# One of three first gathers moved behind the last tile's logits, in the serial stretch before the experts

### What is the reference?

```python
h = x + (merged @ w_o)                        # D_MODEL = 1024
xf = rmsnorm(h, norm2_w)
logits = xf @ w_router + b_router             # 32 experts
top_val, top_idx = lax.top_k(logits, 4)
gate = jax.nn.softmax(top_val, axis=-1)
# per expert e, for the tokens that chose it:
gl = jnp.minimum(xblk @ w_gate[e] + b_gate[e], 7.0)
ul = jnp.clip(xblk @ w_up[e] + b_up[e], -7.0, 7.0)
y  = ((ul + 1.0) * (gl * jax.nn.sigmoid(1.702 * gl))) @ w_down[e] + b_down[e]
# y times the gate is added to its token's row
```

### What does the change do?

The call `gather_first(1)` moves from behind `gather_first(0)` to behind `logits(2)`, ahead of `positions(2)`. The sum over tiles in the two PSUM banks keeps its order 0, 1, 2. No instruction is added or removed, and no wait is changed.

```diff
             positions_before(1)
             positions(1)
             gather_first(0)
-            gather_first(1)
             positions_before(2)
             normed_turned(2)
             logits(2)
+            gather_first(1)
             positions(2)
             gather_first(2)
```

### What does the profiler show before the change?

One profiled execution on the slowest core, in us unless ns is written; L12 is line 12 of the kernel. 1 busy time (PEld: TensorE's weight loads), 2 busy tenths in 40 slices (PEclk: granted clock), 3 DMA queues, 4 the chain that ended last, 5 costly groups with the idle time before them and its releaser, 6 DMA issues.

```text
span 1421.3 us, 16389 instructions
## 1 busy us (share of the span) xinstructions
PE 1377.8 (97%) x7269; PEld 671.3 (47%) x7269; DVE 404.9 (28%) x757; ACT 234.6 (17%) x452; POOL 0.2 (0%) x4
## 2 busy tenths in 40 slices
PE   6999999999999899999999999999999999999996
PEld 4556677665554544434434434344343443434432
DVE  3565254154113332121221221212212122122123
ACT  3344231131001111111111101111111111101112
POOL 0000000000000000000000000000000000000000
PEclk9999999999999999999999999999999999999999
DMA  9333331011625699999999999999999999999993
GB/s 342 121 125 131 119 69 62 0 60 59 235 87 237 268 427 427 432 430 431 430 430 432 433 429 433 432 430 428 433 431 431 430 429 432 430 432 430 426 427 158
DMA packets 54793, 455.71 MB, mean 321 GB/s; under 512 B 12612, under 2 KB 21993, under 8 KB 39872
## 3 DMA queue, kind: packets, MB, share of 16 engines
q1 hardware_dynamic: 54720, 454.63, 77.3%
HBM read 449.98 MB, written 4.64 MB: 320 GB/s over the span
## 4 chain that ended last, share of the span: by engine, by line
PE 84%; DMA 11%; DVE 2%; ACT 2%; issue 0%; SPq 0%; DVEq 0%; ACTq 0%
PE ps L1088 39%; DMA sb_ring<-in_w_up_dram 11%; PE ps L764 9%; PE ps L573 8%; PE ps L1064 5%; PE ps L1125 4%; PE ps L549 4%; PE ps L778 3%; PE ps L981 3%; PE ps L613 1%; ACT sb_xg L1493 1%; PE ps L859 1%; PE ps L1025 1%; DMA sb_cst<-in_consts_dram 1%; PE ps L869 0%
## 5 line engine op out<-in xcount | busy, mean ns | idle before, releaser
L1088 PE MATMUL ps<-sb_ring,sb_xg 128*64 128x512 f32 x2048 | 453.6, 595 | 13.5 <-DMA sb_ring<-in_w_up_dram 9.6
L1088 PEld LDWEIGHTS ps<-sb_ring,sb_xg 128*64 128x64 f32 x2048 | 141.4, 137 | 279.6 <-issue 256.6
L1088 PE MATMUL ps<-sb_ring,sb_hidT 128*64 128x512 f32 x1024 | 226.0, 594 | 0.0
L1088 PEld LDWEIGHTS ps<-sb_ring,sb_hidT 128*64 128x64 f32 x1024 | 72.0, 137 | 139.9 <-issue 139.1
L2006 DVE TENSOR_TENSOR sb_hg<-ps,sb_biases 128x512 f32<-128x512 f32 x32 | 22.1, 691 | 404.3 <-PE ps L549 404.3
L764 PE MATMUL ps<-sb_xn,sb_ring 128*128 128x384 f32 x384 | 133.8, 494 | 0.0
L573 PE MATMUL ps<-sb_xn,sb_ring 128*128 128x384 f32 x384 | 126.3, 487 | 1.4 <-DVE sb_xn L1611 1.4
L2030 DVE TENSOR_TENSOR sb_h<-sb_h,ps 128x512 f32<-128x512 f32 x96 | 61.5, 684 | 125.3 <-PE ps L1125 115.4
L573 PEld LDWEIGHTS ps<-sb_xn,sb_ring 128*128 128x128 f32 x384 | 72.2, 190 | 50.7 <-DVE sb_xn L1611 1.7
L764 PEld LDWEIGHTS ps<-sb_xn,sb_ring 128*128 128x128 f32 x384 | 71.8, 192 | 49.7 <-issue 5.3
L1064 PEld LDWEIGHTS ps<-sb_onehot,sb_xn 128*128 128x128 f32 x720 | 81.5, 192 | 12.2 <-issue 12.2
(11 more groups left out here) (307 smaller groups left out, 949.9 us busy)
## 6 DMA issues: line engine op xcount, KB each, us to landing
sb_ring<-in_w_down_dram SPq DMA_DIRECT2D x26, 4096.0 KB, 26.1
sb_ring<-in_w_up_dram SPq DMA_DIRECT2D x26, 4096.0 KB, 28.8
sb_ring<-in_w_gate_dram SPq DMA_DIRECT2D x25, 4096.0 KB, 30.4
sb_ring<-in_w_gate_dram SPq DMA_DIRECT2D x14, 2048.0 KB, 15.7
sb_ring<-in_w_in_dram SPq DMA_DIRECT2D x12, 2048.0 KB, 10.1
sb_ring<-in_w_up_dram SPq DMA_DIRECT2D x12, 2048.0 KB, 15.2
sb_ring<-in_w_down_dram SPq DMA_DIRECT2D x12, 2048.0 KB, 22.7
sb_ring<-in_w_br_dram SPq DMA_DIRECT2D x2, 2048.0 KB, 8.4
```

The lines of the kernel that those rows point to most:

```text
L1088: last = mm(o, x(k), columns(kind, w, i, j), start=(k == 0), stop=(k == KT8 - 1))
```

### How fast was the old version?

| what | value |
|---|---|
| time, median of 3 (lowest to highest) | 1425.79 us (1424.91 to 1428.54) |
| time of the profiled execution | 1423.13 us |
| its span in the trace | 1421.3 us |
| PE busy | 1377.8 us (97%) |
| VectorE (DVE) busy | 404.9 us (28%) |
| ScalarE (ACT) busy | 234.6 us (17%) |
| DMA, mean over the span | 321 GB/s |
| mean granted TensorE clock | 0.995 |
| the 48 matmuls of `gather_first` (L1025) | 7.5 us busy, 326 ns each |

### Faster or slower?

About level: a run takes 0.15% less time than it did.

The changed kernel takes 1422.58 us, the median of 21 executions (1419.57 to 1424.87), against 1424.91 us for the kernel before on the same chip, also a median of 21, one of which took 3673.30 us. The ratio is 0.9985, 95% interval 0.9979 to 0.9991: 0.15% faster, or 2.1 us by the ratio and 2.3 us by the medians. The profiled execution took 1422.66 us, with a span of 1420.9 us.

A forecast was written before the change was run, and what follows sets the result against it. The prediction took the PE-VectorE chain on the last tile, not PE by itself, to bound the kernel here; 0.3 us from earlier logits plus 1.74 us from the last gather gave about 2.0 us, so 1423.8 us, range 1421.0 to 1426.8.

The forecast's parts named there:

- the step that did not hold: Gathers around the last tile's mask: PE hardly idles before the last gather, so it should run at the full clock.
- The clock's term: Last gather: full clock instead of about half, because the moved gather fills PE's mask wait; 3.65 - 1.91 = 1.74 us less.
- The earlier turning: Last tile's turning: PE can turn the first half of the rows earlier; logits no more than 0.3 us earlier.
- Lasting to the end: Behind the first expert product: 2.3 us of idle DMA can move forward, so the weight stream starts 2.0 us earlier.
- The sum: Chain to the first expert product: 0.3 us from earlier logits plus 1.74 us from the last gather, about 2.0 us.
- opposite case: Gap ahead of last tile's turning: clock falls, logits and moved gather take twice as long; about 3 us net, 1428.8 us.

### Why was the prediction right, and the step that did not hold?

The main cause of the gain is that the gather of tile 1 now fills the time in which TensorE used to wait for the last tile's mask, so that the last gather runs at the full clock. Before, TensorE idled 1.9 us there, and the last gather's 16 instructions ran at half clock: they took 3.65 us, in a second trace 3.78. In the changed kernel they take 2.05 us in both traces. Filling the wait with matmul work that nothing needs, and moving nothing, gave the same 2.05 us, and cut the time from the first gather to the first expert product from 14.88 and 15.23 us to 13.27.

**The clock's term** was put at 1.74 us: half clock for the last gather before, full clock after. It measured 14.88 - 13.27 = 1.61 and 15.23 - 13.27 = 1.96 us. The mean granted clock of all executions gives the same size: 0.9933 over 28 of the old kernel, 0.9945 over 11 of the changed one and over 11 with the wait filled and nothing moved, on one chip. The difference over some 1422 us is 1.7 us, give or take 1.1. The two windows that hold the last gather, in the old kernel and with the wait filled (stretch, its us, busy us of PE, PEld, DVE, ACT, POOL, granted clock, DMA share, GB/s):

```profile
485.70:489.40 3.70, 3.63 (x16) 3.34 (x16) 0.12 (x2) 1.72 (x2) 0.00 (x0) 0.54 0.99 425
```

```profile
485.30:488.20 2.90, 2.08 (x18) 1.89 (x18) 0.84 (x2) 1.65 (x2) 0.00 (x0) 1.00 1.04 441
```

The Trainium skill, "TensorE: Matmul & The Clock Gate", section "HAM oscillation — how this bites in real kernels", describes a kernel whose groups of matmuls are shorter than the wait for data that follows, and where every next group starts throttled. The traces here agree in kind, with 0.54 in the 3.70 us around the old last gather and 1.00 once the wait was filled. They do not show the wait to be the whole reason: in the second trace of the old kernel the fall began 0.4 us into it.

**The earlier turning** was put at no more than 0.3 us, because only the first half of the last tile's rows was ready for TensorE sooner. Counted from the start of tile 0's gather, the mask's last instruction starts at 8.96 us before (in both traces) and at 8.65 and 8.55 us in the changed kernel, so 0.3 and 0.4 us earlier. At the full clock throughout, the stretch is 13.27 us in the old order and 12.87 in the new: 0.40 us. The term was right in kind and perhaps a little small; no experiment isolates it in the times.

**Lasting to the end.** The prediction said that the weight stream would start earlier by as much, since DMA sits idle until the first ring slot is released. With 64 more instructions on the chain the first product came 6.14 us later in the trace, and the median time of its five executions rose by 8.0 us. They are spread over 7 us, and their mean granted clock was 0.9928 against 0.9945, which is 2.4 us of clock; that may be the difference. The remainder behind the first product was 932.1 us, inside the 931.1 to 932.4 of all eight traces, although that product started anywhere from 488.06 to 501.96 us. So a loss in the serial stretch reaches the end. For a gain the traces point the same way: the first load into a released slot was issued 3.7 us after the first product began, in the old kernel (493.81 us after 490.12) and in the second trace of the changed one (493.17 after 489.47). In the 3.9 us from that product on the DMA share rose from 0.40 to 0.61 and 0.89 in the two traces of the changed kernel, so there was still idle time for the stream to move into. The 1.3 us by which the remainder varies bound how exactly this is known.

**The sum.** About 2.0 us was forecast (1423.8 us), and the medians differ by 2.3 us (1422.58 against 1424.91, ratio 0.9985 with interval 0.9979 to 0.9991), in a second series by 2.1 us (ratio 0.9989, 0.9980 to 0.9998). That the total came so close is in part luck. The two traces of each kernel average 15.06 and 13.54 us for the stretch, a gain of 1.5 us: a fall in the new order, which the sum left out, takes some back, and a longer fall in the old order, which it left out as well, gives some.

**The step that did not hold every time.** The prediction counted on full clock for all gathers, and named as its opposite case that the new gap ahead of the last tile's turning would let the clock fall there, at some 3 us of net cost. That fall can happen. In the first trace of the changed kernel TensorE worked 1.44 of the 2.80 us around the gap, and the clock fell at 481.2 us, at the end of the logits, so that the moved gather took 3.58 us instead of 2.03. In the second trace it did not. That the gap brings the fall is not shown: of the four traces with the gap two show a fall at the end of the logits, but of the four with dense work there (tile 1's gather, or matmuls that nothing needs) one, the second of the old kernel, shows it too, 0.4 us behind their end. The cost was overestimated: the logits had all but finished at the full clock, the mask was made while the slow gather ran, and only the excess delayed the chain. The stretch was 14.21 us instead of 12.87, so 1.34 us and not 3. Even with the fall it was shorter than either trace of before.

**Why one pair of traces could mislead.** The first two traces differ by only 0.67 us in this stretch, less than a third of the measured gain, as one had drawn a fall and the other the milder of two. The same page of the Trainium skill, in section "What's actually happening", calls the number of matmuls that run before the throttle is released variable from run to run. The traces agree in kind, for the place of a fall: the same code fell on the moved gather in one execution and nowhere in this stretch in another.

**How far the place matters.** One step further back, behind the positions of the last tile, the moved gather leaves the wait for the mask empty again. The clock was at 0.50 for 6.7 us, the stretch took 15.92 us, and the time was level with the old kernel (ratio 1.0005, interval 0.9992 to 1.0019), although the last tile was turned as early as in the changed kernel.

**What stays open.** The times alone do not separate the clock from the earlier turning. Two kernels with TensorE's work in the same places, the mask wait filled and the turning no earlier, measured 0.9996 (0.9987 to 1.0005) and 0.9984 (0.9974 to 0.9993). The clock's 1.6 to 2.0 us rest on the traces and on the mean granted clocks, the 0.4 us of the earlier turning on single traces. What makes the clock fall at the end of the logits was not found. How often the clock falls in the changed kernel was seen in too few traces to give a rate.

### What carries over to other kernels?

In a serial stretch where TensorE and VectorE hand work back and forth, look at what stands right behind each wait of TensorE: if equal instructions take nearly twice as long there, the half clock may cost about as much again as the wait: here 1.7 us behind 1.9. Independent matmul work can be kept for the longest such wait that comes before work on the chain; here one step later was too late. Where the clock falls shifts between executions, so compare several traces, or the medians of many times, before a few microseconds are put down to a place.

### What did the runs show of the hardware that was not expected?

The clock fell behind waits shorter than 2 us. In the first trace of the old order it fell at 485.9 us, behind 1.9 us of waiting for the mask and 0.8 us for the one-hot columns. Among the experts of the changed kernel it fell at 1242.4 us, after a wait of 1.85 us for weights:

```profile
1240.00:1242.00 2.00, 0.15 (x2) 0.00 (x0) 1.12 (x2) 0.73 (x2) 0.00 (x0) 1.00 1.14 492
1242.00:1246.00 4.00, 4.00 (x12) 1.27 (x14) 0.69 (x1) 0.00 (x1) 0.00 (x0) 0.57 0.95 410
```

These are windows of the changed kernel's first trace: TensorE was busy 0.15 of 2.00 us, and then the clock averaged 0.57 over 4 us. The 32 instructions behind the wait took 8.78 us instead of 7.09. The seven other waits for weights in the same trace left the clock at 1.00, one of 1.86 us among them.

The clock also falls where TensorE is never idle by the trace. Among small matmuls of the trunk, busy 2.00 of 2.00 us in each of five windows from 260 to 270 us, the granted clock of the last was 0.90, and it was at 0.50 right after. All eight traces have such a fall between 269 and 294 us. The beginning of the stretch studied here goes with the number of falls ahead of it: it is 474.5 to 475.2 us in the five traces with this one alone, 476.6 and 477.6 us in the two with another near 16 to 18 us, and 483.0 us in the one with longer falls near 17 and 303 us. That is more than the whole effect of the change.
